# Channels of x read from HBM beside its rows, and 1/rms carried through HBM into every row

### Which function is being tuned?

```python
def rmsnorm(x, gain):
    xf = x.astype(jnp.float32)
    y = xf * lax.rsqrt(jnp.mean(xf * xf, axis=-1, keepdims=True) + EPS)
    return (y * gain.astype(jnp.float32)).astype(x.dtype)

    mod = jax.nn.silu(c) @ w_ada + b_ada
    shift, scale, gate = jnp.split(mod, 3, axis=-1)
    h = rmsnorm(x, g_norm) * (1.0 + scale[:, None]) + shift[:, None]
    z = h @ w_in
    (pv, pg, q, k, v, gg, a_low, mg_pool, mg_gla) = jnp.split(z, SPLIT_POINTS, axis=-1)
    ...   # causal pooling of pv; gated linear attention of q, k, v; both gated
    merged = (jax.nn.sigmoid(mg_pool) * (y_pool @ w_pool_out)
              + jax.nn.sigmoid(mg_gla) * (y_gla @ w_gla_out))
    out = merged @ w_out
    return x + gate[:, None] * out
```

### What does the change do?

For tiles 3 to 8 the host passes x a second time, with channels on the partitions (`xT`). The rows of x are still read, for the sums of squares alone. GpSimd writes each 1/rms as a column of `rsx`; VectorE turns that 128 x 32 tile in 32 x 32 blocks (XW), four short writes put the result into HBM as one row of 512 values, and one read spreads it over all 128 partitions (`rs_b`, XB). Eight channel groups of 128 x 512 float32 come in through four buffers (XT); VectorE multiplies each by `rs_b` and ScalarE applies gain and shift (XG, in two halves). For these tiles XP and XF are gone. The new buffers `xch` lie where hn was.

```diff
--- before.py
+++ after.py
@@ -165,24 +165,32 @@
             out.append(("wso", 0, 0))
         if f in (30, 34, 38, 42):
             out.append(("xr", 0, (f - 30) // 4))
-        if f in (44, 46):
-            out.append(("XL", 2, (f - 44) // 2))
-        if f in (58, 61):
-            s = (58, 61).index(f)
-            out += [("XA", 2, s), ("XL", 2, s + 2)]
+        if f in (38, 40):
+            out.append(("XL", 2, (f - 38) // 2))
+        if f in (44, 47, 51, 54):
+            s = (44, 47, 51, 54).index(f)
+            out.append(("XA", 2, s))
+            if s < 2:
+                out.append(("XL", 2, s + 2))
+        if f == 55:
+            out.append(("XW", 2, 0))
+        if f == 50:
+            out += [("XT", 2, k) for k in range(4)]
         if f == 60:
             out.append(("wsg", 0, 0))
         if f == 62:
             out += [("wso", 0, 1), ("wsg", 0, 1)]
     for j in range(8):
         out.append(("wgo", 0, j))
-        if j in (0, 4):
-            out.append(("XA", 2, 2 + j // 4))
+        if j == 0:
+            out.append(("XB", 2, 0))
+        if j == 6:
+            out += [("XG", 2, 0)] + [("XT", 2, k) for k in range(4, 8)]
     out += [("xr", 1, s) for s in range(NSUB)]
     for j in range(8):
         out.append(("wgo", 1, j))
         if j == 4:
-            out += [("XP", 2, s) for s in range(NSUB)] + [("XF", 2, 0)]
+            out.append(("XG", 2, 1))
     out += [("wo", 0, 0), ("wo", 0, 1), ("al", 2, 0), ("wo", 0, 2), ("up", 2, 0), ("wo", 0, 3), ("us", 2, 0)]
     for s in range(NSUB):
         out += [("wo", 1, s), ("fin", 0, s), ("ys", 0, s)]
@@ -235,15 +243,23 @@
         if f in (9, 13, 20, 28):
             s = (9, 13, 20, 28).index(f)
             out += [("oTp", ti, s), ("yg", ti, s)]
-        if nxt and f in (4, 10, 15, 22):
-            s = (4, 10, 15, 22).index(f)
+        if nxt and f in (3, 6, 10, 13):
+            s = (3, 6, 10, 13).index(f)
             out.append(("XA", ti + 1, s))
             if s + 2 < NSUB:
                 out.append(("XL", ti + 1, s + 2))
+        if nxt and f == 15:
+            out.append(("XW", ti + 1, 0))
+        if nxt and f == 4:
+            out += [("XT", ti + 1, k) for k in range(4)]
+        if nxt and f == 19:
+            out.append(("XB", ti + 1, 0))
+        if nxt and f == 24:
+            out += [("XG", ti + 1, 0)] + [("XT", ti + 1, k) for k in range(4, 8)]
         if f in (8, 12, 17, 19):
             out.append(("xr", ti, (8, 12, 17, 19).index(f)))
         if nxt and f == 29:
-            out += [("XP", ti + 1, s) for s in range(NSUB)] + [("XF", ti + 1, 0)]
+            out.append(("XG", ti + 1, 1))
     out += [("wgo", ti, j) for j in range(8)]
     if nxt:
         out += [("al", ti + 1, 0), ("wo", ti, 0), ("up", ti + 1, 0), ("wo", ti, 1), ("wo", ti, 2), ("us", ti + 1, 0), ("wo", ti, 3), ("ux", ti + 1, 0)]
@@ -344,6 +360,7 @@
         dr[name] = nc.dram_tensor(name, list(shape), F32, kind="ExternalInput").ap()
 
     din("x", [NTOK, D])
+    din("xT", [NT, 128, 8 * T])
     din("cols", [128, 54])
     din("w_blk", [len(NAMES), 128, 4096])
     din("w_al", [128, 256])
@@ -352,6 +369,7 @@
     din("g_final", [D])
     y_out = nc.dram_tensor("y", [NTOK, D], F32, kind="ExternalOutput").ap()
     scr = nc.dram_tensor("wscr", [len(USE), 128, 8 * 512], BF16, kind="Internal").ap()
+    rscr = nc.dram_tensor("rscr", [2, T], F32, kind="Internal").ap()
     order = steps(NT)
     bank, before, number = psum_turns(order)
     blocks = stream(NT)
@@ -396,6 +414,10 @@
         stat = A.new([128, 80], F32)
         decay = [A.new([128, 4, NSUB], F32) for _ in range(2)]
         xt = [A.new([128, D], F32) for _ in range(2)]
+
+        rsx = A.new([128, 2, 32], F32)
+        rst = A.new([128, 32], F32)
+        rs_b = A.new([128, T], F32)
         junk = A.new([128, D], BF16)
         hT = [A.new([128, 8, T], BF16) for _ in range(2)]
         alT = A.new([128, T], BF16)
@@ -433,6 +455,8 @@
         geb, genb = gl, gcum
 
         hn = [A.view(offG + 2048 * i, [128, D], BF16) for i in range(4)]
+
+        xch = [A.view(offG + 2048 * i, [128, T], F32) for i in range(4)]
         gate_bc = A.view(offQ, [128, D], F32)
         tmpG = [A.view(offG + 8192 + 2048 * i, [128, T], F32) for i in range(2)]
         on = [A.view(offG + 12288 + 2048 * i, [128, D], BF16) for i in range(2)]
@@ -454,10 +478,11 @@
 
         names = ["m_" + k for k in KIND] + ["e_" + k for k in KIND]
         names += ["d_cols", "d_wup", "d_wal", "d_wpg", "d_gfin", "d_x0", "d_x1"] + ["d_xs%d" % n for n in range(8)]
+        names += ["d_xc%d" % k for k in range(4)] + ["d_rw", "d_rb"]
         names += ["d_xr%d" % s for s in range(4)] + ["d_y%d" % s for s in range(4)] + ["d_yp%d" % s for s in range(4)]
         names += ["d_in_" + key for key in home] + ["d_keep_" + key for key in home if key not in ("q0", "y0", "m0")] + ["d_w%d" % i for i in range(NSLOT)]
         names += ["k_zero", "k_ident", "k_tri", "k_fill", "k_const", "k_sc", "k_nb", "k_g1", "k_mod", "k_diag"]
-        names += ["m_XP", "x_sq", "x_mean", "x_rs", "x_hn", "x_hT", "x_hTa", "g_ln", "g_scan", "g_geb", "g_dec", "g_done", "s_bf",
+        names += ["m_XP", "x_sq", "x_mean", "x_rs", "x_hn", "x_hT", "x_hTa", "x_mul", "x_turn", "g_ln", "g_scan", "g_geb", "g_dec", "g_done", "s_bf",
                   "o_sq", "o_mean", "o_rs", "o_yg", "p_old", "p_hist", "p_add", "p_comb", "p_fix", "p_out", "w_tmp", "w_sg", "w_so",
                   "f_sq", "f_mean", "f_rs", "f_out"]
         S = {n: es.enter_context(nc.semaphore(n)) for n in names}
@@ -491,8 +516,11 @@
 
         def tile_in(w, ti):
 
-            w.wait_ge(S["x_hT"], 4 * (ti + 1))
-            w.wait_ge(S["x_hTa"], 4 * (ti + 1))
+            if ti < 2:
+                w.wait_ge(S["x_hT"], 4 * (ti + 1))
+                w.wait_ge(S["x_hTa"], 4 * (ti + 1))
+            else:
+                w.wait_ge(S["x_hTa"], 8 * ti)
 
 
         def tensor(eng):
@@ -695,6 +723,11 @@
                     for k in range(4, 8):
                         r = eng.activation(out=hTt[:, k, :], in_=pT[:, k - 4, :], func=AF.Identity, scale=g1_col[:, k:k + 1], bias=shift_col[:, k:k + 1])
                         r.then_inc(S["x_hTa"], 1)
+                elif step == "XG":
+                    for k in range(4 * i, 4 * i + 4):
+                        w.wait_ge(S["x_mul"], 8 * (ti - 2) + k + 1)
+                        r = eng.activation(out=hTt[:, k, :], in_=xch[k % 4], func=AF.Identity, scale=g1_col[:, k:k + 1], bias=shift_col[:, k:k + 1])
+                        r.then_inc(S["x_hTa"], 1)
                 elif step == "al":
                     w.wait_ge(S["m_al"], ti + 1)
                     eng.copy(out=alT, in_=ps1("al", ti, 0)).then_inc(S["e_al"], 1)
@@ -797,6 +830,7 @@
                     eng.memset(hist, 0.0)
                     eng.memset(A_f, 0.0)
                     eng.memset(S_bf, 0.0)
+                    eng.memset(rsx, 0.0)
                     for gi, wd in enumerate((2, 4, 8, 16)):
                         for t in range(wd - 1):
                             eng.memset(invc[:, gi, t:t + 1], 1.0 / (t + 1))
@@ -805,7 +839,7 @@
                     w.wait_ge(S["d_cols"], 16)
                     eng.tensor_scalar(out=nb_alpha, in0=cols[:, 40:44], scalar1=-1.0, scalar2=None, op0=ALU.mult).then_inc(S["k_nb"], 1)
                     w.wait_ge(S["k_const"], 1)
-                elif step == "XA":
+                elif step == "XA" and ti < 2:
                     w.wait_ge(S["x_rs"], n + 1)
                     w.wait_ge(S["m_XP"], 4 * ti)
                     eng.tensor_scalar(out=hn[i], in0=x_of(n)[0], scalar1=stat[:, 2 + n % 2:3 + n % 2], scalar2=None, op0=ALU.mult).then_inc(S["x_hn"], 1)
@@ -829,6 +863,17 @@
                         r = eng.tensor_scalar(out=hTt[:, k, :], in0=pT[:, k, :], scalar1=g1_col[:, k:k + 1], scalar2=shift_col[:, k:k + 1],
                                               op0=ALU.mult, op1=ALU.add)
                         r.then_inc(S["x_hT"], 1)
+                elif step == "XW":
+
+                    w.wait_ge(S["x_rs"], 4 * (ti + 1))
+                    w.wait_ge(S["d_rw"], 64 * (ti - 2))
+                    eng.transpose(out=rst, in_=rsx[:, ti % 2, :]).then_inc(S["x_turn"], 1)
+                elif step == "XG":
+
+                    w.wait_ge(S["d_rb"], 16 * (ti - 1))
+                    for k in range(4 * i, 4 * i + 4):
+                        w.wait_ge(S["d_xc%d" % (k % 4)], 16 * (2 * (ti - 2) + k // 4 + 1))
+                        eng.tensor_tensor(out=xch[k % 4], in0=xch[k % 4], in1=rs_b, op=ALU.mult).then_inc(S["x_mul"], 1)
                 elif step == "us":
                     w.wait_ge(S["g_ln"], ti + 1)
                     w.wait_ge(S["k_tri"], 1)
@@ -1002,8 +1047,13 @@
                         eng.dma_start(out=wpg.rearrange("p g k d -> p (g k d)"), in_=dr["w_pool_group"]).then_inc(S["d_wpg"], 16)
                 elif step == "XA":
                     w.wait_ge(S["x_sq"], n + 1)
```

(31 more changed lines are left out.)

### What did one profiled run look like?

How to read it: one execution, slowest core, us unless ns; L and a number is a source line. 1 busy time by engine, 2 the same in 40 slices (tenths; PEclk the granted TensorE clock), 3 DMA queues, 4 the chain that set the end, 5 groups by cost and what they waited for, 6 DMA issues and landing times.

```text
span 1297.2 us, 19432 instructions; the slowest of 8 cores (1294.0 to 1297.2 us)
## 1 busy us (share of the span) xinstructions
PE 1226.6 (95%) x6628; PEld 599.4 (46%) x6628; DVE 664.6 (51%) x893; ACT 528.6 (41%) x1011; POOL 160.7 (12%) x295
## 2 busy tenths in 40 slices
PE   1569899999999999999999999999999999999996
PEld 1334445554444554445544455445544455444542
DVE  1147833444858244573446543583445734475335
ACT  1344146434153452536434364244525364343531
POOL 2201001111113010011101210021100111012001
PEclk9979999999999999999999999999999999999999
DMA  9999916958655663546535574366634465345531
GB/s 169 202 200 211 207 50 147 208 122 189 221 194 172 219 225 133 162 158 232 195 131 170 178 238 170 125 206 212 227 133 169 156 227 197 129 146 177 205 123 65
DMA packets 38544, 226.92 MB, mean 175 GB/s; under 512 B 4400, under 2 KB 4656, under 8 KB 17200
## 3 DMA queue, kind: packets, MB, share of 16 engines
q1 hardware_dynamic: 34272, 197.70, 44.5%
q0 software_dynamic: 4176, 27.99, 14.1%
HBM read 215.90 MB, written 37.75 MB: 196 GB/s over the span
## 4 chain that ended last, share of the span: by engine, by line
PE 84%; DVE 7%; DMA 5%; issue 2%; ACT 1%; POOL 0%; DVEq 0%; SPq 0%; POOLq 0%; ACTq 0%
PE ps L529 61%; PE ps L541 15%; DMA arena<-w_blk 3%; DVE arena L917 2%; DMA arena<-x 2%; PE ps L653 1%; PE ps L639 1%; PE ps L646 1%; PE ps L640 1%; DVE arena L959 1%; PE ps L569 1%; DVE arena L966 1%; DVE arena L922 1%; PE ps L618 1%; PE ps L599 1%
## 5 line engine op out<-in xcount | busy, mean ns | idle before, releaser
L529 PE MATMUL ps<-arena 128*128 128x512 bf16 x4096 | 900.1, 380 | 10.2 <-DMA arena<-w_blk 6.4
L529 PEld LDWEIGHTS ps<-arena 128*128 128x128 bf16 x4096 | 398.9, 98 | 481.5 <-issue 16.4
L541 PE MATMUL ps<-arena 128*128 128x512 bf16 x1024 | 227.7, 379 | 5.5 <-DVE arena L966 4.7
L541 PEld LDWEIGHTS ps<-arena 128*128 128x128 bf16 x1024 | 98.5, 98 | 126.5 <-issue 13.5
L917 DVE TENSOR_TENSOR arena<-arena 128x1024 f32<-128x1024 f32 (+3 forms) x80 | 98.8, 1235 | 50.3 <-ACT arena L771 43.0
L727 ACT CAST arena<-ps 128x1024 bf16<-128x1024 f32 x32 | 32.4, 1013 | 139.5 <-PE ps L541 139.5
L811 DVE TENSOR_SCALAR arena<-arena 128x1024 bf16<-128x1024 f32 x32 | 24.1, 753 | 125.5 <-POOL arena L1009 125.5
L884 DVE SCALAR_TENSOR_TENSOR arena<-arena,ps 128x256 f32<-128x256 f32 x128 | 53.0, 476 | 53.9 <-PE ps L646 53.9
L944 DVE TENSOR_TENSOR arena<-ps,arena 128x512 bf16<-128x512 f32 x64 | 44.1, 689 | 66.5 <-PE ps L529 66.2
L971 DVE SCALAR_TENSOR_TENSOR arena<-arena 128x1024 f32<-128x1024 f32 x32 | 40.7, 1278 | 63.2 <-POOL arena L1043 63.2
L966 DVE TENSOR_TENSOR arena<-ps,arena 128x1024 f32<-128x1024 f32 x32 | 39.0, 1219 | 63.2 <-PE ps L541 63.2
(11 more groups left out here) (93 smaller groups left out, 930.5 us busy)
## 6 DMA issues: line engine op xcount, KB each, us to landing
arena<-wscr SPq DMA_DIRECT2D x120, 1024.0 KB, 6.8
arena<-x SPq DMA_DIRECT2D x64, 512.0 KB, 8.0
arena<-w_blk POOLq DMA_DIRECT2D x26, 1024.0 KB, 17.7
wscr<-arena SPq DMA_DIRECT2D x20, 1024.0 KB, 12.4
y<-arena SPq DMA_DIRECT2D x32, 512.0 KB, 8.1
arena<-w_pool_group POOLq DMA_DIRECT2D x1, 512.0 KB, 32.0
arena<-g_final SPq DMA_DIRECT2D x1, 512.0 KB, 36.8
arena<-w_alpha_up POOLq DMA_DIRECT2D x1, 128.0 KB, 27.3
```

Source lines behind the costliest of these rows:

```text
L529: r = eng.matmul(pb, lhsT=sl[:, k, c0:c0 + 128], rhs=rhs[:, k, :], start=(k == 0), stop=(k == 7))
L541: r = eng.matmul(pp[:, cb * 512:(cb + 1) * 512], lhsT=lhs[:, k, s * 128:(s + 1) * 128], rhs=sl[cb][:, k, :], start=(k == 0), stop=(k == 7))
```

### What were the times without the change?

| | |
|---|---|
| timed, median of 3 | 1544.95 us (1299.11, 1544.95, 1545.5) |
| profiled execution, its own time | 1298.77 us |
| its span, slowest core (others from 1294.0) | 1297.2 us |
| PE busy | 1226.6 us, 95% |
| DVE busy | 664.6 us, 51% |
| ACT busy | 528.6 us, 41% |
| POOL busy | 160.7 us, 12% |
| moved by DMA | 226.92 MB, mean 175 GB/s |

### Did it help?

Faster: a run takes 0.65% less time than it did.

The changed kernel took 1291.2 us (median of five executions, 1288.98 to 1531.48). Two of the five, and three of five of the kernel before, ran at a lower granted clock on one die and are left out of the comparison. The ratio to the kernel before is 0.9935, with a 95% interval of 0.9914 to 0.9956. On the 1299.1 us of the kernel before that is 8.4 us less, 5.7 to 11.2 us.

A forecast was written before the change was run, and what follows sets the result against it. The prediction took TensorE to bound the kernel where the change acts: 1299.1 us less 10.7 us for the removed transposes, with the added chain costing nothing, gave 1288.4 us. It forecast 1289 us, range 1283 to 1301.

The forecast's parts named there:

- TensorE bounds the kernel: Where the change acts, time follows TensorE, at 9 tenths or more in nearly every slice; VectorE and ScalarE loads count nothing.
- The removal is worth 10.7 us: Tiles 3 to 8: dropping 32 transposes of normalised rows frees TensorE for 1.79 us per tile, 10.7 us in six.
- The chain through HBM: Tiles 3 to 8: short writes and the 1/rms read take 14 to 16 us, fitting the 18 us before VectorE's multiplies.
- its 18 us: VectorE's time in the old order from the turn's place (after 1078.8 us) to the first multiply's (after 1097.0 us).
- five free PSUM banks (8.7 us): If the chain is late, TensorE runs five more banks ahead, 1.74 us each, before blocked gate evacuations stop it.
- The strongest way to the other side: Write and read each take 17.7 us: TensorE loses about 8.5 us in each of six tiles, near 1340 us; over 2% slower: 0.09.

### Why the time came near the forecast, and the steps of the prediction that failed

The main cause: six times 32 transposes left TensorE, which bounds the kernel, and took 1.79 us each time, 10.7 us in all. The tile's period fell from 151.09 to 149.30 us, and with 32 unused transposes per tile put back on TensorE the kernel took 1297.7 us, as long as the kernel before on that chip (ratio 1.0001). Part of the gain was given back once, in the switch from the pair to tile 3: there the read that spreads 1/rms over all rows landed late, and that stretch took 194.0 us on the slowest core where 190.6 us was to be had. The changed kernel took 1291.2 us, ratio 0.9935. The step that failed is the one that put this read at nothing in all six tiles.

- **TensorE bounds the kernel, and VectorE's and ScalarE's loads are worth nothing by themselves: right.** VectorE was busy for 1.4 us more and ScalarE for 15.6 us more, TensorE for 10.1 us less, and the kernel got faster.
- **The removal is worth 10.7 us: right for the instructions, small for the whole.** Between the same two points of the two traces, the last five tiles gained 10.0 us, and the switch to the first of the six 2.2 us where nothing disturbed it: 12.2 us. With 32 unused transposes per tile put back and nothing reading them, 10.7 us of that returned in the trace; the other 1.6 us (the two make 12.3 by rounding) are waits and order around the old evacuation of PSUM, one wait of 0.43 us among them, and were not in the sum. With the read of 1/rms issued earlier the kernel took 1285.5 us, 12.2 us under the kernel before.
- **The chain through HBM (VectorE's turn, four short writes, the read into every row) fits, with two microseconds to spare: right in five tiles, wrong in one.** The forecast took its 18 us and its landing times from tile 7 and from the medians, and applied them to all six. In tile 7 the read had landed 12 us after the turn, and the multiplies began 16.7 us after the turn, without a wait. In the switch from the pair to the third tile the queue also carries the writes of weight blocks to HBM, 1 MB each and 14.2 us to landing. There it was 29.5 us from the turn to the landing on the slowest core: the short writes were issued at 314 us, the read only at 329 us, behind such a block, and it took 10.4 to 14.1 us by core where the median is 5.5. VectorE stood 1.8 to 5.6 us for it.
- **If the chain is late, five free PSUM banks (8.7 us) keep TensorE going: mis-sized.** VectorE was away from the banks for the wait and for the multiplies themselves, 5.6 and 2.5 us, and had a second group of multiplies to do 8 us after the first, before it had caught up. TensorE waited 2.95 us for these banks on the slowest core, where the stretch was 3.4 us longer than undisturbed, and not at all on three of the eight; the time is that of the slowest core. That VectorE's second group is what kept it from catching up is read from its timeline; no run takes that group away.
- **The strongest way to the other side, a chain as slow as 17.7 us twice in every tile, near 1340 us:** it happened in milder form, in one of six tiles, and for both transfers. With the read issued earlier SyncE stood for the landing of the short writes, 12.8 to 17.6 us after their issue; the read itself took 10.4 to 14.1 us in the changed kernel. On its slowest core VectorE was ready for the multiplies 24 us after the turn and not 18, so they were 5.6 us late and not 17.

The sum as it was measured, on the slowest cores of the two profiled executions: 1.0 us more in the start-up, which differs between cores and executions by more than that (the low-rank projection of tile 2 started at 163.7 to 166.8 us before, at 165.7 to 167.8 after); 1.2 us more in the switch, where 2.2 us less was to be had; 10.0 us less behind it; together 7.8 us. The forecast (a sum of 1288.4 us, given as 1289) came close in part by luck: the 1.6 us missing from the removal and the 3.4 us missing for the late read have opposite signs.

The read's landing in the switch went by what stood ahead of it: issued ahead of the weight block writes it took 5.3 to 6.6 us, behind one 10.4 to 14.1 us (9.9 to 13.1 us with the transposes put back), behind two 13.0 to 14.9 us. In the last two cases a weight block read stood ahead as well, but in tile 7 the read stood right behind such a block read and landed in 5.5 us. The Trainium skill, "DMA: Bandwidth & Descriptors", section "Queues, rings and completion order", says that each DMA engine consumes the descriptors of a queue's ring in ring order. These times agree with that order, though none of the runs looks at a single ring.

### What carries over to other kernels?

When a change adds a short transfer that an engine will wait for, look in the queue's own timeline for what is issued ahead of it, in each place where it occurs and above all in the first: a steady tile says nothing of the tile in which the pipeline changes its form. Moving such an issue ahead of a megabyte is a free edit, here worth 3.9 us by the ratios (1285.5 us at 0.9905 against 1291.2 us at 0.9935, with intervals that overlap a little) and 3.4 us in the trace of the slowest core. A place in an engine's program is not a time: with the read placed four projections later, SyncE issued it at 325.0 to 329.2 us, against 326.5 to 329.2 us in the changed kernel.

And split a gain by stretches before calling it one thing: the time of the whole kernel with the transposes put back equals that of the kernel before, while in the trace, from the start of tile 2's low-rank projection to the end, 1.6 us of the gain is still there. A median with an interval of some 1.4 us to either side and a start-up that differs by 2 to 3 us between cores do not show so little.

### What did the runs show of the hardware?

- The same read of 256 KB into 128 partitions took 5.5 us or 14.1 us to land on one core of one execution, by what was queued ahead of it.
- Four writes of 512 bytes each to HBM let the read that waited for them go only 12.8 to 17.6 us after their issue, in the stretch in which weight blocks are written to HBM too; in a tile without block writes the read followed after 5 us.
- VectorE's turn of a 128 x 32 float32 tile took 0.20 us, and its product of two 128 x 512 float32 tiles 0.68 us, as much as the products with a bf16 result that it already did (0.69 us).
- Transposes of 128 x 128 bf16 cost what their spacing says: 1.79 us for 32, so 56 ns each, though the trace shows each with 219 ns.
- Slack on the bounding engine moves with its own load: with the transposes put back TensorE stood at most 0.7 us in the switch, against 2.95 us, though VectorE still stood up to 4.8 us for the late read.
